# Three 130-column products per k in the narrow units, and the first stage's taps, weight low parts and gate products on VectorE

## The chip, the cores and the metric

One Trainium2 chip, all 8 cores. Each core runs the same program on its own 128 latent tokens (with a halo) and on all 256 context tokens. The metric is the device time of the slowest core in microseconds (us).

## The reference, cut to what matters

Two layers of a trunk with D = 1024: a Conformer convolution module with a gated ConvFFN behind it, then windowed attention with a ConvFFN behind it. The parts that the change touches:

```python
# layer 0, the mixer
a, gt = split(h @ w_in + b_in)                  # 1024 -> 2 x 1024  ("glu")
z = a * sigmoid(gt)
z = depthwise_conv(z, dw_w, dw_b)               # 31 taps, per channel
z = silu(layer_norm(z, ln_g, ln_b)); y = z @ w_out + b_out
# layer 1, on the core's own 128 tokens and one on each side (130 columns)
q, k, v = split(h @ w_qkv); ...; y = o @ w_o
z = depthwise_conv(h @ w_up, conv_w, conv_b)    # 3 taps, 1024 -> 2 x 2816
gate, val = split(z); y = (silu(gate) * val) @ w_down
```

## The kernel before

Everything lies transposed: channels on the 128 partitions, tokens along the free axis. A weight matrix is streamed as tiles of 1024 x 128 numbers, one tile for each "unit" of work (`plan()`). To keep fp32 accuracy with fp32r products, each operand is taken apart: the high part is a rounded copy (ScalarE, L712), the low part the difference. The low part of a weight tile is made by GpSimd (L546) or by VectorE (L1073), as the unit's `lo` says; `split(u)` is the name on each engine. Three weight buffers (`SPLIT = 3`; seven in layer 1's FFN) let the split of a unit run ahead of its products.

A wide unit (`unit`, products at L1491) makes three products for each of the 8 slices k: high weight by high input, low weight by high input, and high weight by low input, each over the unit's columns (338, 324 or 322 in one bank). A narrow unit (`narrow_unit`, L1520 and L1521) does the 130 columns of layer 1: high and low input lie side by side, and one product of 260 columns with the high weight and one of 260 columns with the low weight give four terms in two halves of a bank. VectorE adds the halves (`join_halves`, a reduce at L1343) into SBUF, and counts `narrow_out`. Narrow units are the 8 query units of qkv, the 8 of wo and the 44 of up1. Each of the 22 `down1` units makes 16 products of 256 columns (L1782) into four banks that stay open.

The order is written out by hand for each engine and every engine goes through it in order; semaphores tie them together. In layer 1's FFN the order is up1 (gate), up1 (value), down1 of two steps before, 22 times.

The first stage (glu, 16 units, with 40 tiles of the adaLN matrix between them at L1557) feeds the 31-tap convolution, one channel tile after the other (8 rounds). A round of VectorE has two chains, `even` and `odd`, of scalar_tensor_tensor instructions over 676 columns (L1193; the first of each chain is a tensor_scalar, L1195). Some of the taps of each round (`POOL_TAPS = [2, 7, 8, 8, 8, 8, 8, 10]`, 59 of 248) are made as products by ScalarE (L812) and added up by GpSimd (L614, L617); VectorE adds that sum to `odd` (L1200) and closes the round with two additions into `T` (L1207, L1208), which count `conv_done`. GpSimd also makes the gate products of each channel tile (L639, L640, and L643 for the edges) and all low parts of the glu weights (L546). ScalarE copies each unit out of PSUM (L824, L826), copies adaLN rows (L726) and makes the high parts (L712): the high part of unit u + 2 comes after the row copies of unit u - 1. When `conv_done` of the last round is there, TensorE finishes the layer norm's sums (L1594) and the cm units begin.

Of the kernel before, what the change touches and what calls it, by code (L numbers as in the profile page):

```python
# [70 lines left out]
H_SUMS_AT = [3, 2, 3, 2]  # L71
Z_RING = 8
# [7 lines left out]
POOL_TAPS = [2, 7, 8, 8, 8, 8, 8, 10]  # L80

LN_EARLY = 5

WO_SPLITS_AT = 6
TAP_LIST = [(k, t) for k in range(KT) for t in range(POOL_TAPS[k])]

# [18 lines left out]
def plan():  # L105

    units = []
    for i in range(KT):
        units += [dict(name="glu", i=i, j=j, nt=KT, out="act", lo="pool") for j in range(2)]
    for part in range(2):  # L110
        units += [dict(name="cm", n=n, part=part, nt=KT, out="act", lo="pool" if part == 0 and n < SPLIT or n % 2 else "dve") for n in range(KT)]
# [10 lines left out]
    for t in range(12):  # L122
        units.append(dict(name="qkv", t=t, nt=KT, out="narrow" if t < KT else "act", lo="pool" if t % 2 else "dve"))
    units += [dict(name="wo", n=n, nt=KT, out="narrow", lo="pool" if n % 2 else "dve") for n in range(KT)]
    for f in range(FT + 2):
        if f < FT:
            units += [dict(name="up1", f=f, j=j, nt=KT, out="narrow", lo="dve") for j in range(2)]
        if f >= 2:
            units.append(dict(name="down1", f=f - 2, nt=KT, out=None, lo="dve"))
    counts = dict(act=0, dve=0, narrow=0)  # L130
# [5 lines left out]
    for u, x in enumerate(units):  # L136
# [53 lines left out]


def adds_by(q):

    return sum(1 for _, t in TAP_LIST[:q] if t)

# [22 lines left out]
def backbone(nc, xg, xh, wstream, adastream, vec, consts, bconsts, edges, rope, out):  # L218
    with ExitStack() as ctx:
# [58 lines left out]
        pool_sum = [sb(f"pool_sum{j}", [P, CONV_N], F32, rC + 2720 * (2 + j)) for j in range(2)]  # L278
# [29 lines left out]
        u1 = [[cg[i][:, 2 * P + 160 * j:2 * P + 160 * j + NQT] for i in range(2)] for j in range(2)]  # L308
# [18 lines left out]
        def sem(name):  # L327
            return ctx.enter_context(nc.semaphore(name))
# [7 lines left out]
        unit_done, out_act, narrow_out = sem("unit_done"), sem("out_act"), sem("narrow_out")  # L336
# [6 lines left out]
        z_mul, z_ready, act_tap, pool_tap, dw_even, dw_odd, conv_done = (sem(n) for n in ("z_mul", "z_ready", "act_tap", "pool_tap", "dw_even", "dw_odd", "conv_done"))  # L343
# [41 lines left out]
        def wait_out(eng, u):  # L385

            x = UNITS[u]
            if x["out"] == "narrow":
                eng.wait_ge(narrow_out, x["out_count"])
            elif x["name"] == "up0":  # L390
                eng.wait_ge(val_tap if x["j"] else gate_tap, 2 * x["e"] + 2)
            elif x["name"] == "down0" and x["g"]:
# [3 lines left out]

        def tap_product(q):

            return (tot, inv)[q % 2][:, 0:CONV_N]

        def taps_at(u):

            k, j = u // 2 - 1, u % 2
            if k < 0:
                return range(0)
            first, n = sum(POOL_TAPS[:k]), POOL_TAPS[k]
            return range(first + n // 2 * j, first + (n if j or k == KT - 1 else n // 2))
# [129 lines left out]
        def _(pool):  # L537
# [64 lines left out]
            def taps(which):  # L602

                for q in which:
                    k, t = TAP_LIST[q]
                    if t == 0:
                        continue
                    acc = pool_sum[k % 2]
                    pool.wait_ge(act_tap, q + 1)
                    if t == 1:  # L610
                        if k >= 2:

                            pool.wait_ge(conv_done, k - 1)
                        TT(acc[:], tap_product(q - 1), tap_product(q), ALU.add).then_inc(pool_tap, 1)  # L614
                    else:
                        pool.wait_ge(pool_tap, adds_by(q))
                        TT(acc[:], acc[:], tap_product(q), ALU.add).then_inc(pool_tap, 1)  # L617

# [11 lines left out]
            for x in units_of("glu"):  # L630
                u, i = x["u"], x["i"]
                if u:
                    split(u + SPLIT - 1)
                if x["j"] == 0:
                    taps(taps_at(u))
                    continue

                wait_out(pool, u)
                TT(zp[:, i, 0:G_LAT], lin[i % 2][:, 0:G_LAT], gate[i % 2][:, 0:G_LAT], ALU.mult)  # L639
                TT(zp[:, i, ZP_C:ZP_C + CTX], lin[i % 2][:, G_LAT:G], gate[i % 2][:, G_LAT:G], ALU.mult).then_inc(z_mul, 1)  # L640
                pool.wait_ge(z_mul, i + 1)
                ends = zp[:, i, 3:545].rearrange("p (a b) -> p a b", a=2)[:, :, 0:256].rearrange("p a (c d) -> p a c d", c=2)[:, :, :, 0:HALO]
                TT(ends, ends, z_edge, ALU.mult).then_inc(z_ready, 1)  # L643
                taps(taps_at(u))
            split(2 * KT + SPLIT - 1)
            taps(taps_at(2 * KT))

# [53 lines left out]
        def _(act):  # L701
# [101 lines left out]
            def taps(which):  # L803

                for q in which:
                    k, t = TAP_LIST[q]
                    if t == 0:
                        act.wait_ge(z_ready, k + 1)
                    if q >= 2:

                        act.wait_ge(pool_tap, max(adds_by(q - 1), adds_by(q) if TAP_LIST[q - 2][1] == 0 else 1))
                    A(tap_product(q), zp[:, k, 1 + t:1 + t + CONV_N], ACT.Identity, scale=col("dw_w", k * CW + t),  # L812
                      bias=col("dw_b", k) if t == 0 else 0.0).then_inc(act_tap, 1)


            g = ADA_FIRST
            for x in units_of("glu"):
# [12 lines left out]
                taps(taps_at(u))  # L830
            ahead(2 * KT)

            for k in range(KT):
                if k == LN_EARLY:
                    taps(taps_at(2 * KT))
# [118 lines left out]
            for x in units_of("qkv"):  # L954
# [4 lines left out]
                if t >= KT:  # L959

                    act.wait_ge(qk_lo, t - 1)
                    act.wait_ge(unit_done, u + 1)
# [54 lines left out]
            for x in units_of("wo"):  # L1017
# [5 lines left out]
                wait_out(act, u)  # L1023
                A(t1[:, n], y1[:, n], ACT.Square).then_inc(squared_out, 1)
# [9 lines left out]
            for x in UNITS[AT["up1"]:]:  # L1034
# [11 lines left out]
                wait_out(act, u)  # L1046
                tap = 4 * (f + FT * j)
                A((cv if j else cg)[f % 2][:, 0:OWN], u1[j][f % 2][:, 1:1 + OWN], ACT.Identity, scale=col("cw1", tap + 1),
# [15 lines left out]
        def _(dve):  # L1064
# [113 lines left out]

            made = dict(even=0, odd=0)
            for k in range(KT):  # L1180
                begin = POOL_TAPS[k]
                chains = (("even", even, range(begin, CW, 2), dw_even), ("odd", odd, range(begin + 1, CW, 2), dw_odd))
                dve.wait_ge(z_ready, k + 1)
                for i in range(len(chains[0][2])):
                    for name, acc, ts, done in chains:
# [8 lines left out]
                        else:  # L1194
                            TS(acc[:], src, tap, 0.0, ALU.mult, ALU.add).then_inc(done, 1)  # L1195
                        made[name] += 1

                dve.wait_ge(pool_tap, adds_by(sum(POOL_TAPS[:k + 1])))
                dve.wait_ge(dw_odd, made["odd"])
                TT(odd[:], odd[:], pool_sum[k % 2][:], ALU.add).then_inc(dw_odd, 1)  # L1200
                made["odd"] += 1
# [137 lines left out]
            def join_halves(x, dst):  # L1339

                b = x["bank"]
                dve.wait_ge(unit_done, x["u"] + 1)
                nc.vector.reduce_sum(dst, PS[:, b, 0:2 * NQT].rearrange("p (a b) -> p b a", a=2), AX_X).then_inc(narrow_out, 1)  # L1343


            def rope(t):
# [8 lines left out]
                if t < KT:  # L1355
                    if t >= 2:

                        dve.wait_ge(qk_lo, t - 1)
                    join_halves(UNITS[AT["qkv"] + t], b)
# [62 lines left out]
            for x in units_of("wo"):  # L1422
# [3 lines left out]
                join_halves(x, y1[:, n])  # L1426
# [7 lines left out]
            for x in UNITS[AT["up1"]:]:  # L1434
                u, f = x["u"], x["f"]
                if x["name"] == "up1":
                    join_halves(x, u1[x["j"]][f % 2])
# [9 lines left out]
                mid, dst, done, tap = u1[j][f % 2], (cv if j else cg)[f % 2][:, 0:OWN], val_tap if j else gate_tap, 4 * (f + FT * j)  # L1447
# [25 lines left out]
        def _(pe):  # L1473
# [35 lines left out]

            def narrow_unit(x, both, fresh=()):  # L1510

                u, (w_high, w_low) = x["u"], parts_of(x["u"])
                wait_lo(pe, u)
                for before in x["before"]:
                    wait_out(pe, before)
                to = PS[:, x["bank"], 0:2 * NQT].rearrange("p (a b) -> p a b", a=2)
                for k in range(KT):
                    for wait in fresh:
                        wait(k)
                    MM(to, w_high[:, k, :], both(k), start=(k == 0), stop=False)  # L1520
# [388 lines left out]
```

## Time and profile before

| | us |
|---|---|
| median of 3 runs (1320.17 to 1327.94) | 1326.93 |
| the profiled execution, its own time | 1320.26 |
| its slowest core's span (core 6) | 1318.1 |
| the other cores' spans | 1307.6 to 1316.9 |
| busy on core 6: PE, PEld | 1096.6, 1022.4 |
| busy on core 6: DVE, ACT, POOL | 888.4, 565.3, 364.8 |
| share of the chain that ended last: PE L1491 | 39% |
| the same: DVE L1193; PE L1520, L1521, L1782 | 15%; 11% |

The span goes from the first to the last instruction of a core; the execution's own time is 2.2 us longer. PE is TensorE's matmuls, PEld its weight loads (they run beside matmuls), DVE VectorE, ACT ScalarE, POOL GpSimd, SP the queue that issues DMAs. The chain is followed back from the last instruction, at each step to what released it. The granted clock is the share of 2.4 GHz that TensorE was given.

### The profile page before, as it was taken

The numbers are of one execution on the slowest core, as the hardware profiler recorded it, in microseconds if no ns is written. First come the engines' busy times: TensorE is split into PE (matmuls) and PEld (weight loads), VectorE is DVE, ScalarE is ACT, GpSimd is POOL, SyncE is SP. The second block draws the span as 40 slices with busy tenths as digits, with TensorE's granted clock in tenths as the row PEclk, the third lists the DMA queues.
The fourth block names the chain that finished last, engine by engine and source line by source line (L and its number), as shares of the span: only waits on it lengthen the run. The fifth ranks groups of instructions, "written<-read, shape, count | busy, mean of one in ns | idle before, by whom it ended". The sixth has DMA issues, their size and how long they took to land.

```text
span 1318.1 us, 18464 instructions; the slowest of 8 cores (1307.6 to 1318.1 us)
## 1 busy us (share of the span) xinstructions
PE 1096.6 (83%) x7434; PEld 1022.4 (78%) x7434; DVE 888.4 (67%) x1174; ACT 565.3 (43%) x958; POOL 364.8 (28%) x244
## 2 busy tenths in 40 slices
PE   4599996644169779999999999999965978779997
PEld 2488876522169769999999999999964866679997
DVE  0658999999977887442154533555688553579997
ACT  2433533332076475322233312334436365466663
POOL 0638977766054740000000000000352222210000
PEclk9699997866579988888899999999987989768888
DMA  9878975510014324212212222123331150348770
GB/s 297 308 251 273 283 244 174 179 52 16 0 33 129 96 65 146 79 58 72 79 65 78 60 87 80 65 81 97 112 108 48 49 176 32 113 139 254 248 223 17
DMA packets 38180, 163.57 MB, mean 124 GB/s; under 512 B 4304, under 2 KB 5584, under 8 KB 31696
## 3 DMA queue, kind: packets, MB, share of 16 engines
q1 hardware_dynamic: 38096, 162.40, 38.9%
q8 instruction: 59, 0.97, 0.3%
q14 instruction: 25, 0.20, 0.1%
HBM read 161.86 MB, written 0.52 MB: 123 GB/s over the span
## 4 chain that ended last, share of the span: by engine, by line
PE 55%; DVE 31%; ACT 5%; issue 3%; POOL 3%; DMA 2%; SPq 1%; POOLq 0%; DVEq 0%; ACTq 0%
PE PS L1491 39%; DVE odd L1193 8%; DVE even L1193 7%; PE PS L1520 4%; PE PS L1521 4%; PE PS L1782 3%; DMA ada_slot<-adastream 2%; DVE inv L1082 2%; POOL w_lo L546 2%; ACT w_hi L712 1%; DVE h L1123 1%; PE PS L1530 1%; DVE y L1151 1%; DVE T L1131 1%; DVE a_both L1140 1%
## 5 line engine op out<-in xcount | busy, mean ns | idle before, releaser
L1491 PE MATMUL PS<-a_both,w_hi 128*128 128x324 f32 (+1 forms) x1792 | 378.7, 322 | 26.0 <-POOL w_lo L546 13.1
L1491 PEld LDWEIGHTS PS<-a_both,w_hi 128*128 128x128 f32 x1792 | 305.5, 198 | 30.3 <-POOL w_lo L546 14.4
L546 POOL TENSOR_TENSOR w_lo<-raw,w_hi 128x1024 fp32r<-128x1024 f32 x48 | 134.6, 2808 | 555.8 <-ACT w_hi L712 555.7
L1491 PE MATMUL PS<-a_both,w_lo 128*128 128x324 f32 (+1 forms) x896 | 237.0, 321 | 0.0
L1073 DVE TENSOR_TENSOR w_lo<-raw,w_hi 128x1024 fp32r<-128x1024 f32 (+1 forms) x118 | 145.2, 1231 | 96.7 <-ACT w_hi L712 96.6
L712 ACT ACTIVATE w_hi<-raw 128x1024 fp32r<-128x1024 f32 (+1 forms) x166 | 171.1, 1037 | 48.0 <-PE PS L1491 46.6
L1491 PEld LDWEIGHTS PS<-a_both,w_lo 128*128 128x128 f32 x896 | 164.1, 198 | 0.3
L1193 DVE SCALAR_TENSOR_TENSOR odd<-zp,vec_sb,odd 128x676 f32<-128x676 f32 x83 | 129.8, 1564 | 0.0
L1193 DVE SCALAR_TENSOR_TENSOR even<-zp,vec_sb,even 128x676 f32<-128x676 f32 x90 | 120.7, 1341 | 0.0
L1491 PE MATMUL PS<-z_hi,w_hi 128*128 128x322 f32 x352 | 95.3, 325 | 6.1 <-POOL w_lo L546 4.5
L1491 PE MATMUL PS<-z_hi,w_lo 128*128 128x322 f32 x352 | 94.3, 322 | 0.0
L1491 PE MATMUL PS<-z_lo,w_hi 128*128 128x322 f32 x352 | 89.5, 322 | 0.4 <-DVE z_lo L1295 0.4
L1491 PE MATMUL PS<-g_hi,w_hi 128*128 128x338 f32 x256 | 65.1, 337 | 8.5 <-ACT g_hi L742 8.5
L1491 PEld LDWEIGHTS PS<-z_hi,w_hi 128*128 128x128 f32 x352 | 65.7, 201 | 6.8 <-POOL w_lo L546 4.7
L1520 PE MATMUL PS<-n_both,w_hi 128*128 128x260 f32 x216 | 60.8, 313 | 11.9 <-POOL n_both L575 8.9
L1283 DVE SCALAR_TENSOR_TENSOR cg<-PS,vec_sb,cg 128x644 f32<-128x644 f32 (+1 forms) x26 | 20.4, 784 | 73.4 <-ACT cg L901 69.7
L1565 PEld LDWEIGHTS PS<-vec_sb,ada_row 128*128 128x128 f32 x192 | 28.4, 210 | 50.3 <-issue 47.3
L812 ACT ACTIVATE inv<-zp,vec_sb 128x676 f32<-128x676 f32 x29 | 25.4, 876 | 96.3 <-POOL pool_sum L614 60.8
L1491 PEld LDWEIGHTS PS<-z_hi,w_lo 128*128 128x128 f32 x352 | 65.7, 202 | 0.2
L1491 PEld LDWEIGHTS PS<-z_lo,w_hi 128*128 128x128 f32 x352 | 64.0, 201 | 0.7 <-DVE z_lo L1295 0.7
L1491 PE MATMUL PS<-g_hi,w_lo 128*128 128x338 f32 x256 | 62.9, 328 | 0.0
L1491 PE MATMUL PS<-g_lo,w_hi 128*128 128x338 f32 x256 | 59.2, 323 | 2.9 <-DVE g_lo L1140 2.9
(257 smaller groups left out, 2182.1 us busy)
## 6 DMA issues: line engine op xcount, KB each, us to landing
raw<-wstream SPq DMA_DIRECT2D x186, 512.0 KB, 4.2
ada_slot<-adastream SPq DMA_DIRECT2D x43, 1024.0 KB, 7.9
raw<-wstream SPq DMA_DIRECT2D x16, 448.0 KB, 3.2
ada_early<-adastream SPq DMA_DIRECT2D x5, 1024.0 KB, 21.0
xin<-xg SPq DMA_DIRECT2D x1, 2704.0 KB, 13.8
h<-xh SPq DMA_DIRECT2D x1, 2584.0 KB, 34.9
out<-y SPq DMA_DIRECT2D x4, 128.0 KB, 1.9
vec_sb<-vec SPq DMA_DIRECT2D x1, 421.5 KB, 3.2
```

The lines of the kernel that those rows point to most:

```text
L546: TT(lo[:, 0:nt], raw[:, 0:nt], hi[:, 0:nt].bitcast(F32), ALU.subtract).then_inc(lo_pool, 1)
L712: A(parts_of(u)[0][:, 0:nt], raw[:, 0:nt], ACT.Copy).then_inc(hi_ready, 1)
L812: A(tap_product(q), zp[:, k, 1 + t:1 + t + CONV_N], ACT.Identity, scale=col("dw_w", k * CW + t), bias=col("dw_b", k) if t == 0 else 0.0).t ...
L1073: TT(lo[:, 0:nt], raw[:, 0:nt], hi[:, 0:nt].bitcast(F32), ALU.subtract).then_inc(lo_dve, 1)
L1082: last = nc.vector.reciprocal(inv[:, lo:hi], tot[:, lo:hi])
L1193: STT(acc[:], src, tap, acc[:], ALU.mult, ALU.add).then_inc(done, 1)
L1283: STT(dst, PS[:, b:b + parts, 0:HALF], col("cw0", tap), dst, ALU.mult, ALU.add).then_inc(done, 1)
L1491: last = MM(PS[:, b + i, 0:n], w[:, k, :], mv(k)[:, c:c + n], start=start, stop=stop)
L1520: MM(to, w_high[:, k, :], both(k), start=(k == 0), stop=False)
L1521: last = MM(to, w_low[:, k, :], both(k), start=False, stop=(k == KT - 1))
L1565: last = MM(ada_sums(l, f, f + 1), ada_row[:, g % 2, r * P:(r + 1) * P], vec_sb[:, VEC["pick"][0]:VEC["pick"][0] + 2], start=True, stop=True)
L1782: last = MM(last_sums(n), w[:, n, :], z1_both[:, f], start=(f == 0 and part == 0 and n % 2 == 0), stop=(f == FT - 1 and part == 1), skip_g ...
```

## The change

Three parts.

1. The narrow units of qkv, wo and up1 call `unit` with one part of 130 columns: for each k high by high, low weight by high, and for the slice before it high weight by low, 24 products of 130 columns where there were 16 of 260, all summed in one place of the bank. `join_halves` is gone. For the query units ScalarE copies the bank to `rb` (with the waits that the reduce had); for wo it copies to `y1` and squares straight from PSUM; for up1 ScalarE's centre tap and VectorE's two outer taps read PSUM, and the bank is given back by the last tap (`gate_tap`, `val_tap`). In `down1` the product with the low weight covers only the high input: 8 products of 256 columns and 8 of 128.
2. All 31 taps of every round are VectorE's (with the bias in the first); ScalarE's products, GpSimd's sums and the addition at L1200 are gone.
3. The low parts of glu units 3 to 15 and of cm units 0 to 2 are made by VectorE. In round k it makes those of units 2k + 5 and 2k + 6 ahead of its fourth and eighth pair of taps, and the gate product of channel tile k + 1 ahead of the twelfth pair. Units 3 and 4 and the product of tile 0 come ahead of the first round. GpSimd has only the first three low parts and the input's.

```diff
-    for i in range(KT): units += [dict(name="glu", ..., lo="pool") for j in range(2)]
+    for i in range(KT): units += [dict(name="glu", ..., lo="pool" if 2 * i + j < SPLIT else "dve") for j in range(2)]
-            n_banks = 2 if x.get("part") is None and x["out"] != "narrow" else 1
+            n_banks = 2 if x.get("part") is None and not x.get("thin") else 1
...
+SPLITS_BETWEEN = (3, 7)
+PRODUCT_BETWEEN = 11
+            def z_product(i):
+                wait_out(dve, 2 * i + 1)
+                TT(zp[:, i, 0:G_LAT], lin[i % 2][:, 0:G_LAT], gate[i % 2][:, 0:G_LAT], ALU.mult)
+                TT(zp[:, i, ZP_C:ZP_C + CTX], lin[i % 2][:, G_LAT:G], gate[i % 2][:, G_LAT:G], ALU.mult).then_inc(z_mul, 1)
+                dve.wait_ge(z_mul, i + 1)
+                ...
+                TT(ends, ends, z_edge, ALU.mult).then_inc(z_ready, 1)
+            def between_taps(k, i):
+                if i in SPLITS_BETWEEN:
+                    u = 2 * k + SPLIT + 2 + SPLITS_BETWEEN.index(i)
+                    if u < AT["cm"] + SPLIT:
+                        split(u)
+                elif i == PRODUCT_BETWEEN and k + 1 < KT:
+                    z_product(k + 1)
+            split(SPLIT); split(SPLIT + 1); dve.wait_ge(pads_set, 1); z_product(0)
             for k in range(KT):
-                begin = POOL_TAPS[k]
-                chains = (("even", even, range(begin, CW, 2), dw_even), ("odd", odd, range(begin + 1, CW, 2), dw_odd))
+                chains = (("even", even, range(0, CW, 2), dw_even), ("odd", odd, range(1, CW, 2), dw_odd))
                 for i in range(len(chains[0][2])):
+                    between_taps(k, i)
...
-                dve.wait_ge(pool_tap, adds_by(sum(POOL_TAPS[:k + 1])))
-                TT(odd[:], odd[:], pool_sum[k % 2][:], ALU.add).then_inc(dw_odd, 1)
...
-                    narrow_unit(x, lambda k: a_both[:, :, k, Q0:Q0 + NQT], prepared(5) if t == 0 else ())
+                    unit(x, lambda k: a_hi[:, k], lambda k: a_lo[:, k], [(Q0, NQT)], prepared(5) if t == 0 else None)
...
-                    narrow_unit(x, lambda k: n_both[:, k])
+                    unit(x, lambda k: n_hi[:, k], lambda k: n_lo[:, k], [(0, NQT)])
...
-                for part, w in enumerate((w_high, w_low)):
-                    for n in range(KT):
-                        last = MM(last_sums(n), w[:, n, :], z1_both[:, f], ...)
+                for n in range(KT):
+                    MM(last_sums(n), w_high[:, n, :], z1_both[:, f], ...)
+                    last = MM(last_sums(n)[:, 0], w_low[:, n, :], z1_hi[:, f], ...)
```

## Rows read from the trace of the kernel before

**Rows 1.** Spans and mean granted TensorE clock of two cores (span, clock).
```profile
core 0: 1309.8 us, clock 0.894
...
core 6: 1318.1 us, clock 0.875
```

**Rows 2.** Stages of core 6: window, length, busy by engine, granted clock, DMA share, GB/s.
```profile
115.00:336.00 221.00, 154.34 (x1148) 126.28 (x1144) 220.02 (x154) 79.10 (x115) 160.15 (x80) 0.82 0.50 162
...
1011.00:1062.00 51.00, 45.24 (x275) 43.37 (x276) 33.63 (x72) 24.11 (x53) 12.31 (x8) 0.89 0.13 42
...
1130.00:1165.00 35.00, 18.64 (x121) 17.22 (x119) 27.04 (x45) 19.75 (x41) 14.07 (x17) 0.68 0.49 151
1165.00:1306.00 141.00, 140.17 (x1051) 140.17 (x1052) 123.96 (x236) 89.71 (x150) 0.78 (x1) 0.82 0.63 191
```

**Rows 3.** Chain of waits: first DVE product of the third and the seventh round.
```profile
166.97 2.04 DVE even L1195
...
309.64 2.01 DVE even L1195
```

**Rows 4.** Timeline of core 6, taps inside one round (start, duration, engine, line).
```profile
243.37 2.05 POOL L617 TENSOR_TENSOR pool_sum<-pool_sum,tot 128x676 f32<-128x676 f32 x1
...
243.87 2.27 DVE L1193 SCALAR_TENSOR_TENSOR even<-zp,vec_sb,even 128x676 f32<-128x676 f32 x1
...
266.43 0.91 DVE L1193 SCALAR_TENSOR_TENSOR even<-zp,vec_sb,even 128x676 f32<-128x676 f32 x1
...
267.26 0.91 DVE L1193 SCALAR_TENSOR_TENSOR odd<-zp,vec_sb,odd 128x676 f32<-128x676 f32 x1
```

**Rows 5.** Timeline, DVE, last round: its first and its last instruction.
```profile
342.27 0.57 DVE L1195 TENSOR_SCALAR even<-zp,vec_sb 128x676 f32<-128x676 f32 x1
...
360.44 0.42 DVE L1208 TENSOR_TENSOR T<-even,odd 128x256 f32<-128x256 f32 x1
```

**Rows 6.** Timeline, DVE, start of the convolution.
```profile
80.67 0.57 DVE L1195 TENSOR_SCALAR even<-zp,vec_sb 128x676 f32<-128x676 f32 x1 [15.25 <-POOL zp L643]
```

**Rows 7.** Timeline, ACT, the high parts of units 4, 5 and 6.
```profile
82.31 1.05 ACT L712 ACTIVATE w_hi<-raw 128x1024 fp32r<-128x1024 f32 x1
...
93.71 1.05 ACT L712 ACTIVATE w_hi<-raw 128x1024 fp32r<-128x1024 f32 x1
...
105.72 1.05 ACT L712 ACTIVATE w_hi<-raw 128x1024 fp32r<-128x1024 f32 x1
```

**Rows 8.** Groups by line, DVE, 500 to 905 us: the low part of a weight tile.
```profile
L1073 DVE TENSOR_TENSOR w_lo<-raw,w_hi 128x1024 fp32r<-128x1024 f32 x45 | 55.0, 1223 | 40.5 <-ACT w_hi L712 40.5
```

**Rows 9.** Timeline, PE, core 0: first products of two down1 units.
```profile
1192.20 1.11 PE L1782 MATMUL PS<-z_both,w_hi 128*128 128x256 f32 x8
...
1197.93 1.11 PE L1782 MATMUL PS<-z_both,more_hi 128*128 128x256 f32 x8
```

**Rows 10.** Timeline, PE, core 6: the same.
```profile
1192.95 1.23 PE L1782 MATMUL PS<-z_both,more_hi 128*128 128x256 f32 x8
...
1199.35 1.23 PE L1782 MATMUL PS<-z_both,w_hi 128*128 128x256 f32 x8
```

**Rows 11.** Timeline, weight loads, core 6: first and last of 40 for the halo query.
```profile
1106.86 0.19 PEld L1700 LDWEIGHTS PS<-ks,qh_hi 128*128 128x128 f32 x1
...
1111.33 0.19 PEld L1704 LDWEIGHTS PS<-ks,qh_lo 128*128 128x128 f32 x1
```

**Rows 12.** The same 40 weight loads on core 0.
```profile
1097.96 0.22 PEld L1700 LDWEIGHTS PS<-ks,qh_hi 128*128 128x128 f32 x1
...
1103.16 0.22 PEld L1704 LDWEIGHTS PS<-ks,qh_lo 128*128 128x128 f32 x1
```

**Rows 13.** Granted clock of core 6, last stretch of the layer-1 FFN.
```profile
1294.00:1306.00 12.00, 12.00 (x103) 12.00 (x102) 8.28 (x19) 5.63 (x12) 0.00 (x0) 1.00 0.01 2
```

**Rows 14.** Granted clock of two stretches of core 0.
```profile
1080.00:1104.00 24.00, 20.95 (x149) 17.80 (x150) 9.58 (x31) 12.04 (x35) 5.58 (x7) 0.81 0.00 1
1170.00:1292.00 122.00, 118.20 (x971) 116.38 (x970) 116.94 (x221) 82.67 (x139) 0.00 (x0) 1.00 0.68 212
```

More of the change, by code:

```diff
@@ L108, in plan @@
     for i in range(KT):
-        units += [dict(name="glu", i=i, j=j, nt=KT, out="act", lo="pool") for j in range(2)]
+        units += [dict(name="glu", i=i, j=j, nt=KT, out="act", lo="pool" if 2 * i + j < SPLIT else "dve") for j in range(2)]
     for part in range(2):
-        units += [dict(name="cm", n=n, part=part, nt=KT, out="act", lo="pool" if part == 0 and n < SPLIT or n % 2 else "dve") for n in range(KT)]
+        units += [dict(name="cm", n=n, part=part, nt=KT, out="act", lo="pool" if n % 2 and (part or n >= SPLIT) else "dve") for n in range(KT)]
     done = 0
@@ L122, in plan @@
     for t in range(12):
-        units.append(dict(name="qkv", t=t, nt=KT, out="narrow" if t < KT else "act", lo="pool" if t % 2 else "dve"))
-    units += [dict(name="wo", n=n, nt=KT, out="narrow", lo="pool" if n % 2 else "dve") for n in range(KT)]
+        units.append(dict(name="qkv", t=t, nt=KT, out="act", thin=t < KT, lo="pool" if t % 2 else "dve"))
+    units += [dict(name="wo", n=n, nt=KT, out="act", thin=True, lo="pool" if n % 2 else "dve") for n in range(KT)]
     for f in range(FT + 2):
         if f < FT:
-            units += [dict(name="up1", f=f, j=j, nt=KT, out="narrow", lo="dve") for j in range(2)]
+            units += [dict(name="up1", f=f, j=j, nt=KT, out="dve", thin=True, lo="dve") for j in range(2)]
         if f >= 2:
             units.append(dict(name="down1", f=f - 2, nt=KT, out=None, lo="dve"))
-    counts = dict(act=0, dve=0, narrow=0)
+    counts = dict(act=0, dve=0)
     lo_counts = dict(dve=0, pool=0)
@@ L600, in beside @@
                     join_step(x, step)
[L602 to L617, printed above, removed]
             nc.gpsimd.memset(silu_c[:], 0.0)
@@ L629, in _ @@
                 low(first_norm, k)
[L630 to L646, printed above, removed]
             def ln_scale(part):
@@ L1446, in _ @@
                 j = x["j"]
[L1447 removed]
+                mid, dst, done, tap = PS[:, x["bank"]], (cv if j else cg)[f % 2][:, 0:OWN], val_tap if j else gate_tap, 4 * (f + FT * j)
                 dve.wait_ge(centre1, 2 * f + j + 1)
@@ L1508, in unit @@
                     last.then_inc(unit_done, 1)
[L1510 to L1520, printed above, removed]
-                    last = MM(to, w_low[:, k, :], both(k), start=False, stop=(k == KT - 1))
-                last.then_inc(unit_done, 1)
             def ones_sum(tile, waits, w, bank, sem_, n=KT):
@@ L1766, in _ @@
             for x in units_of("wo"):
-                narrow_unit(x, lambda k: n_both[:, k], [lambda k: pe.wait_ge(o_lo, k + 1)] if x["n"] == 0 else ())
+                unit(x, lambda k: n_hi[:, k], lambda k: n_lo[:, k], [(0, NQT)],
+                     (lambda k: pe.wait_ge(o_hi, k + 1), lambda k: pe.wait_ge(o_lo, k + 1)) if x["n"] == 0 else None)
             post_sum(own_join)
```

77 lines of the change are left out of this document (23 added, 54 removed).

## The prediction

> **What bounds the kernel now.** First the cores: core 6 ends last at 1318.1 us with a mean granted clock of 0.875, core 0 is 8.3 us shorter at 0.894 [rows 1]. So the clock alone moves the result by more than half a per cent, and every price of TensorE is wanted at two clocks. Then the windows by stage on core 6 [rows 2]. In 115 to 336 us VectorE is busy for 220 of 221 us, beside 160 us of GpSimd, while TensorE has 154: the convolution is bound by VectorE. In 1165 to 1306 us (layer 1's FFN) TensorE's matmuls and its weight loads both fill 140.2 of 141 us, VectorE 124: bound by TensorE. The two stages between are mixed: qkv (1011 to 1062) has TensorE busy for 45 of 51 us, wo and the join behind it (1130 to 1165) for 18.6 of 35.
>
> Next, the inside of the convolution. Rounds three to six take (309.64 - 166.97) / 4 = 35.7 us each [rows 3]. The timeline shows why: a tap of VectorE that runs beside a sum of GpSimd takes 2.27 us, one alone starts 0.83 us after the one before it [rows 4]. Last, the weight loads, as each product has its own: a period of the FFN (48 products) is 1197.93 - 1192.20 = 5.73 us on core 0, 0.1194 us a product [rows 9], and 1199.35 - 1192.95 = 6.40 us on core 6, 0.1333 us [rows 10]. Core 0 had the full clock (2.4 GHz) there [rows 14], core 6 a mean of 0.82 [rows 2].
>
> **The convolution (parts 2 and 3 of the change).** The last round before has no GpSimd work beside it: 21 taps and three additions in 360.86 - 342.27 = 18.6 us [rows 5]. With 31 taps, ten more at 0.833 [rows 4], less the addition of `pool_sum` (estimate 0.85, between the two closing additions' forms [rows 5] and a tap), a round of taps alone is 26.1 us. A low part of 1024 columns takes VectorE 1.22 [rows 8], two of them 2.45. The gate product on VectorE is in no row; its three instructions have 420, 256 and 60 columns, and 0.42 us for an addition of 256 columns [rows 5] puts it between 0.9 and 1.5; I take 1.1. A round with all of it: 29.6 us.
>
> The first round starts later. VectorE now wants the low part of unit 4 before the first gate product, and its high part ends at 82.31 + 1.05 = 83.4 [rows 7]; with 1.22 and 1.1 the first tap is at 85.7, where it was at 80.67 [rows 6]. Three pairs of taps later (4.3 us: 90.0) it wants the low part of unit 5, whose high part is ready at 94.0 (93.71 + 1.05, less the tap of 0.75 that ScalarE no longer makes ahead of it) [rows 7]; four pairs on (6.7 us) that of unit 6, ready at 106.0. So it stands for 4 us twice. The round: 94.0 + 1.2 + 6.7 = 101.9, then 106.0 + 1.2 + 6.7 = 113.9, the product 1.1, nine taps 7.5, closing 1.0: 123.5. From then on the high parts are ahead of it: they come every 12 us [rows 7], so unit 7's at about 118, and it is wanted at 127.8. TensorE falls behind VectorE instead: round k brings two low parts in 29.6 us, where its two units with their adaLN tiles need some 24 (twice the 12 us between high parts [rows 7]). It is not late for a gate product: that of tile k + 1 needs unit 2k + 3, whose low part came in round k - 1. Behind a waiting low part stand only VectorE's taps and the loads of SP, which wait for the low part three units back, with the adaLN tiles behind them; a low part two units ahead of its use leaves them over 10 us.
>
> End: 123.5 + 6 x 29.6 + 26.1 (the last round has neither low parts nor a product) = 327.2, against 360.9 [rows 5]. That is **-33 us**, and what follows (layer norm, cm) starts on `conv_done` as before. Bounds: 0.9 instead of 1.5 for the product and 1.13 for a low part give -36; if TensorE or ScalarE held VectorE up by 2 us in every round, -19. ScalarE and GpSimd lose their taps, which hid behind VectorE and bring nothing of their own but the end of the contention.
>
> **The narrow units (part 1).** 260 columns become 130, and 16 products become 24. What does a product of 130 columns cost? The nearest row is the halo query: 40 loads and products in fives of 256, 256, 128, 2 and 2 columns. On core 6 they come at (1111.33 - 1106.86) / 39 = 0.1146 us [rows 11], on core 0 at (1103.16 - 1097.96) / 39 = 0.1333 [rows 12], where the granted clock was 0.81 [rows 14]. Products of 2 columns cost nearly what those of 260 do: the load of 128 fp32 columns sets the pace, not the columns. Taking the two of 256 out at 0.1194 leaves (5 x 0.1146 - 2 x 0.1194) / 3 = 0.112 for a small one. So 130 columns: 0.112 to 0.1146 at the full clock (I take 0.112), 0.1333 at 0.81, where both kinds cost the same.
>
> A rule on paper says otherwise. The Trainium skill, "TensorE: Matmul & The Clock Gate", section "Back-to-back issue gap", gives some 81 ns a product for 128 columns with a load each. By it a narrow unit would not be dearer than before; the halo rows, with 115 ns for 2 columns, speak against it.
>
> Layer 1's FFN: a period has 48 products of 130 columns, 8 of 256 and 8 of 128, 64 instead of 48. Full clock: 56 x 0.112 + 8 x 0.1194 = 7.23 us against 5.73, times 22 = +33. At 0.81: 64 x 0.1333 = 8.53 against 6.40, times 22 = +47. On core 6 the low clock let go before 1294 us [rows 13], so about 125 us of the stage had it. If that much has it again: 3.5 us for the first 16 products at the half clock as now, 125 us for 937, and the other 455 of 1408 at 0.112 (51 us) make 179.5 against 141: **+38**. VectorE loses the two reduces of a period (it was busy for 124 of 141 us) and ScalarE and the three weight tiles of a period fit into 7.2 us as they did into 5.73; the taps from PSUM keep their count. A bank is held until its last tap, but four are used in turn, two periods. None of this is late.
>
> wo: eight units of 24 instead of 16 products: 2.7 us against 1.9 each at the full clock, 3.2 against 2.1 at 0.81. But the stage has 16 us without a product in 35 [rows 2], in part waits for low parts that longer units hide. Between 0 and +8.5; I take **+3**, as the units stand in one row and the join waits for the last. qkv: the same numbers for eight units, but VectorE's rope work and the fourth join stand between them; longer units cost up to +6, the eight reduces that leave VectorE are worth up to -4. I take **0**.
>
> Sum: -33 + 38 + 3 + 0 = +8 on the profiled execution, 1320.3 to 1328. The profile is 6.7 us faster than the median of 1326.9, and the long low-clock stretch that I carry over is in part what made a slow core slow, so of the 6.7 I add half: **1331 us**.
>
> **The rivals.** *Full clock in the FFN.* With 130 columns a product, TensorE's array works half as densely, and the low clock may stay away. Then core 6 has 160 us against 141 (+19) and the other cores +33 on shorter spans: core 5-like cores, 3 us ahead of core 6, come out last, at 1315 - 33 + 33 + 3. Time: 1326.9 - 3 = 1325. For: core 0 had it before [rows 14]. Against: on core 0 the low clock also held in attention, where products are sparse [rows 14].
>
> *Low clock through the whole FFN, wo and qkv: slower.* All 1408 products of the slowest core at 0.1333 make 188 to 189 us, +48, wo +5, qkv +3: 1326.9 - 33 + 56 - 4 (it was partly so before) = 1346. It decides from about 170 us of low clock on; core 6 had it for about 125 us of this stage before.
>
> *The half clock.* 130 columns in 0.112 us are few; if the clock fell to 1.2 GHz in the FFN, a product would take twice 0.112 (an estimate from [rows 11]), the stage 22 x 64 x 0.224 = 315 us: 1327 - 33 + 174 = 1468. Against: the halo query kept its pace for 4.5 us with 644 columns in 0.573 us, as sparse as this.
>
> *Small products are cheap.* If 130 columns took 81 ns, a period would be 56 x 0.081 + 8 x 0.1194 = 5.5 us, 5 us less over the stage: 1326.9 - 33 - 5 = 1289. That is the time by the rule of the page named above.
>
> *The convolution gives less.* If VectorE stands in every round as in the first, for a high part or a unit, it gains 15 instead of 33: 1349. The change would then not do what its order is written for. Against: the spare 6 us of TensorE in each round.
>
> **How the numbers follow.** Forecast (low clock for about 125 us, 1331) 45%; full clock (1325) 25%; low clock throughout (1346) 14%; half clock 5%; cheap small products (1289) 7%; a poorer convolution (1349) 4%. A difference of 1% (13 us: under 1313.7 or over 1340.2) is about what a measurement can tell from none. Faster by more: the 7%, and 6 of the 25 for a convolution at -36 with a quiet clock: 0.13. Slower by more: 12 of the 14, the 5 and 4, and 6 of the forecast's 45: 0.27. Within: 0.60. The range has 1309 below (full clock, the best convolution, a small loss in wo: 1325 - 3 - 13 for the spread of the clock) and 1351 above; it leaves out the half clock, the cheap products and some of the ends.
>
> **What would show it.** VectorE's taps at 0.83 us throughout, rounds of 29 to 30 us, two waits of 4 us for ScalarE in the first, the end near 327 us. In the FFN, weight loads at 0.112 us at the full clock and 0.133 at 0.81, periods of 7.2 or 8.5 us, TensorE without gaps, VectorE under 75% busy. Wrong: small products under 0.1 us, gaps of TensorE that wait for a tap's bank or a low part, taps of 2.2 us with GpSimd idle, or convolution rounds over 32 us.

## The result, and the profile after

The changed kernel takes 1471.25 us (median; 1468.46 to 1491.59), the kernel before 1328.11 in the same rounds: a ratio of 1.1082 [1.1046, 1.1118], 143 us slower. The forecast was 1331 us with a range up to 1351; what came is the rival called the half clock (1468 us, 5%). In the profiled execution cores 4 to 7 are 1% longer than cores 0 to 3, from stages ahead of wo, so lengths are compared on core 0.

The page of the profile after, of core 4: busy time by engine, the granted clock in 40 slices, and a group of products of the narrow units (count, busy, mean ns of one).

```profile
PE 1297.5 (88%) x7914; PEld 1229.9 (84%) x7914; DVE 824.6 (56%) x1205; ACT 525.8 (36%) x915; POOL 177.2 (12%) x153
...
PEclk9799987756897888999999999867895555555556
...
L1424 PE MATMUL PS<-n_both,w_hi 128*128 128x130 f32 x432 | 138.4, 415 | 9.6 <-POOL n_both L552 8.9
```

Beside core 6 of the kernel before, TensorE is busy for 201 us more, VectorE for 64 less, and GpSimd for half as long. The line of the clock tells where to look: the last ten slices of 36.7 us, which are wo and layer 1's FFN, show fives and a last six. Spans and mean clocks of two cores:

```profile
core 0: 1450.6 us, clock 0.816
...
core 4: 1469.4 us, clock 0.788
```

Before, core 0 had 0.894 and core 6 had 0.875 [rows 1]. The windows by stage (length, PE, PEld, DVE, ACT, POOL, granted clock, DMA share, GB/s), of core 0:

```profile
115.00:336.00 221.00, 156.22 (x1168) 130.14 (x1160) 215.17 (x285) 40.25 (x66) 0.00 (x0) 0.84 0.50 163
...
1110.00:1160.00 50.00, 36.39 (x168) 35.60 (x167) 23.28 (x42) 20.82 (x45) 8.64 (x15) 0.50 0.30 95
1160.00:1440.00 280.00, 279.26 (x1319) 279.11 (x1318) 104.61 (x183) 85.84 (x140) 0.00 (x0) 0.51 0.28 91
```

and of core 4:

```profile
1160.00:1440.00 280.00, 280.00 (x1313) 280.00 (x1313) 106.58 (x184) 89.00 (x143) 0.00 (x0) 0.50 0.28 95
```

0.50 is the lower of the two levels, 1.2 GHz, for 280 us in which TensorE and its weight loads never stand. VectorE is busy for 38% of the stage, so nothing but TensorE bounds it. The chain of core 4 gives the size:

```profile
1100.52 41.21 PE PS L1424 x192
...
1303.58 10.24 PE PS L1424 x48
1317.24 10.24 PE PS L1424 x48
```

A period (48 products of 130 columns here, 16 of down1 before the next) is 1317.24 - 1303.58 = 13.66 us (13.65 on core 0), 0.2133 us for each of 64 products; it was 5.73 or 6.40 us for 48 [rows 9, 10]. The eight units of wo take 41.2 us, 5.15 each.

On core 0 the whole difference can be laid out. Before, its span was 1309.8 [rows 1]; in that trace layer 1's FFN runs from its first product at 1160.81 to 1298.5, 137.7 us. After, the span is 1450.6 and the stage runs from 1140.68 to 1439.3, 298.6 us. So the stage brings +160.9 and its start -20.1, together the +140.8 of the spans. From the first product of wo to the first of the FFN it is 41.1 us before (1119.71 to 1160.81) and 59.2 after (1081.48 to 1140.68): +18.1. At wo's first product core 0 was thus 38.2 us ahead. The end of the convolution makes 32.0 of them (328.8 against 360.8); where the other 6.2 come from isn't shown, but the attention ahead of wo had 0.81 before [rows 14] and 1.00 after.

The low clock ends before the stage does. Its last three down1 units follow one another without a narrow unit between them, so their products have 256 and 128 columns in turn; they start at 1430.87, and inside them the clock rises (core 0):

```profile
1430.00:1436.50 6.50, 6.50 (x33) 6.50 (x32) 1.29 (x4) 2.25 (x4) 0.00 (x0) 0.50 0.01 4
1436.80:1439.20 2.40, 2.40 (x22) 2.31 (x21) 0.00 (x0) 0.00 (x0) 0.00 (x0) 1.00 0.00 0
```

There a pair of products goes from 0.43 to 0.23 us. That is why the stage takes 298.6 us and not 22 periods of 13.65 (300.3).

The convolution did nearly what was forecast. VectorE's timeline after, core 4 (start, duration; in brackets the idle time before and who ended it):

```profile
85.45 0.59 DVE L1112 TENSOR_TENSOR zp<-lin,gate 128x420 f32<-128x420 f32 x1
85.96 0.42 DVE L1113 TENSOR_TENSOR zp<-lin,gate 128x256 f32<-128x256 f32 x1
86.41 0.22 DVE L1116 TENSOR_TENSOR zp<-zp,edge 128x60 f32<-128x60 f32 x1
86.67 0.63 DVE L1147 TENSOR_SCALAR even<-zp,vec_sb 128x676 f32<-128x676 f32 x1
...
94.86 1.23 DVE L1003 TENSOR_TENSOR w_lo<-raw,w_hi 128x1024 fp32r<-128x1024 f32 x1 [3.75 <-ACT w_hi L654]
...
106.97 1.23 DVE L1003 TENSOR_TENSOR w_lo<-raw,w_hi 128x1024 fp32r<-128x1024 f32 x1 [4.21 <-ACT w_hi L654]
...
124.63 0.63 DVE L1147 TENSOR_SCALAR even<-zp,vec_sb 128x676 f32<-128x676 f32 x1
...
324.25 0.92 DVE L1145 SCALAR_TENSOR_TENSOR even<-zp,vec_sb,even 128x676 f32<-128x676 f32 x1
325.08 0.92 DVE L1145 SCALAR_TENSOR_TENSOR odd<-zp,vec_sb,odd 128x676 f32<-128x676 f32 x1
...
329.08 0.42 DVE L1156 TENSOR_TENSOR T<-even,odd 128x256 f32<-128x256 f32 x1
```

These answer to [rows 4 to 6]. A tap starts 0.83 us after the one before it everywhere, the two waits of the first round are 3.75 and 4.21 us, and the end is at 329.5 (360.9 on core 6 before).

### The profile page after: what moved, and what is told of

The parts are those of the page before. It is cut to its first block, busy times and chain, and to the rows that moved or that the text cites. A ratio compares the mean times of both kernels' runs of the same rounds, so it can differ in the third digit from the quotient of the medians.

```text
span 1469.4 us, 19250 instructions; the slowest of 8 cores (1449.6 to 1469.4 us)
## 1 busy us (share of the span) xinstructions
PE 1297.5 (88%) x7914; PEld 1229.9 (84%) x7914; DVE 824.6 (56%) x1205; ACT 525.8 (36%) x915; POOL 177.2 (12%) x153
## 4 chain that ended last, share of the span: by engine, by line
PE 66%; DVE 25%; ACT 4%; DMA 2%; issue 2%; SPq 1%; POOL 1%; POOLq 0%; DVEq 0%; ACTq 0%
PE PS L1424 56%; DVE even L1145 6%; DVE odd L1145 6%; PE PS L1701 4%; DMA ada_slot<-adastream 2%; DVE inv L1012 1%; DVE w_lo L1003 1%; PE PS L1702 1%; PE PS L1449 1%; ACT w_hi L654 1%; DVE a_both L1070 1%; DVE T L1061 1%; DVE h L1053 1%; DVE y L1081 1%; PE PS L1476 1%
## 5 line engine op out<-in xcount | busy, mean ns | idle before, releaser
L1424 PE MATMUL PS<-a_both,w_hi 128*128 128x324 f32 (+2 forms) x1920 | 421.5, 329 | 23.7 <-POOL w_lo L523 11.5
L1424 PE MATMUL PS<-a_both,w_lo 128*128 128x324 f32 (+2 forms) x960 | 264.4, 328 | 0.0
L1424 PE MATMUL PS<-n_both,w_hi 128*128 128x130 f32 x432 | 138.4, 415 | 9.6 <-POOL n_both L552 8.9
L523 POOL TENSOR_TENSOR w_lo<-raw,w_hi 128x1024 fp32r<-128x1024 f32 x32 | 77.2, 2419 | 556.0 <-ACT w_hi L654 555.9
L1424 PE MATMUL PS<-n_both,more_hi 128*128 128x130 f32 x400 | 128.7, 415 | 0.0
L1424 PEld LDWEIGHTS PS<-n_both,w_hi 128*128 128x128 f32 x432 | 119.5, 333 | 10.0 <-POOL n_both L552 9.2
L1424 PEld LDWEIGHTS PS<-n_both,more_hi 128*128 128x128 f32 x400 | 111.0, 333 | 0.0
L1424 PE MATMUL PS<-n_both,w_lo 128*128 128x130 f32 x216 | 89.6, 415 | 0.0
L1424 PE MATMUL PS<-n_both,more_lo 128*128 128x130 f32 x200 | 83.0, 415 | 0.0
L1424 PEld LDWEIGHTS PS<-n_both,w_lo 128*128 128x128 f32 x216 | 71.9, 333 | 0.0
```

The costliest lines, as they stand in the source:

```text
L523: TT(lo[:, 0:nt], raw[:, 0:nt], hi[:, 0:nt].bitcast(F32), ALU.subtract).then_inc(lo_pool, 1)
L1424: last = MM(PS[:, b + i, 0:n], w[:, k, :], mv(k)[:, c:c + n], start=start, stop=stop)
```

## The experiments

The theory: with 130 columns behind every load of 128, the stage gets 1.2 GHz, at which every product takes twice as long. The rivals: the 24 loads or the order of the new unit are slow in themselves; the taps that read PSUM disturb TensorE; down1's new products do it; or the clock is lost in an earlier stage and carried on.

**One part at a time.** `e1_conv_only` has parts 2 and 3 of the change on the kernel before, with `narrow_unit`, `join_halves` and `down1` as they were:

```diff
-POOL_TAPS = [2, 7, 8, 8, 8, 8, 8, 10]
+SPLITS_BETWEEN = (3, 7)
+PRODUCT_BETWEEN = 11
```

> Parts 2 and 3 of the change alone (taps, low parts and gate products on VectorE); the narrow units as before. Theory (the low granted clock comes from the narrow products alone): layer 1's FFN keeps its granted clock of 0.81 to 1.00 and its 5.73 to 6.40 us a period; the convolution ends near 327 us instead of 361: 1328 - 34 = 1294 us, 1285 to 1302. Rival (the loss has a share from the convolution part, say a clock that comes back later): over 1310 us.

Measured: 1275.66 us against 1308.12 on that chip, ratio 0.9754 [0.9715, 0.9794]. The times expected of the first four runs count from 1328 us; the kernel before took 1308 on this chip, so it is the ratios that can be compared (1294 of 1328 is 0.974). The same kernel in five rounds:

> The convolution-only kernel again, as the measure for the next one on the same chip: ratio 0.975 to the kernel before.

1276.18 against 1309.08: 0.9749 [0.9736, 0.9763], 32.9 us faster. `e2_narrow_only` has part 1 alone, with the convolution of before:

```diff
-                    narrow_unit(x, lambda k: n_both[:, k])
+                    unit(x, lambda k: n_hi[:, k], lambda k: n_lo[:, k], [(0, NQT)])
```

> Part 1 alone (three products of 130 columns, ScalarE's copies, the smaller down1); the convolution as before. Theory: the granted clock is 0.50 through layer 1's FFN, a product takes 0.214 us, a period 13.7 us, and the time is the change's plus the 34 us of the convolution: 1471 + 34 = 1505 us, 1495 to 1515. Rival (the half clock needs both parts): 1360 to 1375, the FFN at 7.2 to 8.5 us a period.

1487.93 against 1308.12: 1.136 [1.1331, 1.139], 180 us slower. The windows of layer 1's FFN, first of the convolution alone (core 0), then of the narrow units alone (core 1):

```profile
1119.00:1245.00 126.00, 124.77 (x1008) 123.11 (x1006) 115.83 (x221) 84.98 (x142) 0.00 (x0) 0.98 0.74 212
```

```profile
1190.00:1460.00 270.00, 270.00 (x1268) 270.00 (x1267) 103.75 (x178) 84.45 (x137) 0.00 (x0) 0.50 0.29 96
```

The parts add up (-0.025 and +0.136 make 1.111, measured 1.108), and the low clock comes with part 1 alone. Part 1 is to blame, but this doesn't yet tell its 24 loads from its columns.

**The same loads, twice the columns.** `e3_pad260` is the changed kernel; only the moving operand and the place in the bank differ. Each of the 24 products takes 260 columns (high and low input side by side) into three places of 130. The middle one gets just the sum that the changed kernel has, and all readers take that; the outer two are computed and unused. Order, loads and the taps from PSUM stay, and the waits too, but for one on the low input, which comes some products earlier in the first unit of qkv and of wo.

```diff
+                    if both:
+                        at = 0 if mv is lo else NQT
+                        to = PS[:, b, at:at + 2 * NQT].rearrange("p (a b) -> p a b", a=2)
+                        return MM(to, w[:, k, :], both(k), start=start, stop=stop, skip_group_check=True)
```

> The changed kernel with its 24 products a narrow unit, but each of 260 columns instead of 130: the other half of the input runs along and lands beside the result, unused. Same loads, same waits, same readers of PSUM. Theory (too few columns for each weight load let the clock fall): the FFN has a clock of 0.81 to 1.00 again, products every 0.119 to 0.133 us, a period of 7.6 to 8.5 us, 1328 - 34 + 41 to 47 + some 5 for wo and qkv = 1340 to 1346 us, although each product does twice the work; 1330 to 1355. Rival (the clock falls for the 24 loads a unit, for the reads of PSUM, or for the waits): 0.50 as before, 1471 us or more.

1306.73 against 1308.12: 0.9984 [0.9963, 1.0004]. Twice the columns, and the kernel takes a tenth less than the changed one (0.9984 against 1.1082). Windows of the FFN on core 0 and core 6, then TensorE's timeline at the start of the stage on core 0 (x2: two products in one line):

```profile
1130.00:1290.00 160.00, 160.00 (x1355) 160.00 (x1353) 108.68 (x191) 90.61 (x149) 0.00 (x0) 1.00 0.52 162
...
1130.00:1290.00 160.00, 160.00 (x1325) 160.00 (x1324) 106.59 (x184) 89.15 (x143) 0.00 (x0) 0.97 0.53 166
```

```profile
1124.84 0.58 PE L1426 MATMUL PS<-n_both,w_hi 128*128 128x260 f32 x1 [8.91 <-POOL n_both L552]
1125.22 0.42 PE L1426 MATMUL PS<-n_both,w_lo 128*128 128x260 f32 x1
1125.44 0.42 PE L1426 MATMUL PS<-n_both,w_hi 128*128 128x260 f32 x1
...
1128.23 0.28 PE L1426 MATMUL PS<-n_both,w_lo 128*128 128x260 f32 x1
1128.35 0.40 PE L1426 MATMUL PS<-n_both,w_hi 128*128 128x260 f32 x2
1128.58 0.28 PE L1426 MATMUL PS<-n_both,w_lo 128*128 128x260 f32 x1
```

The stage begins at 1.2 GHz, after 8.9 us in which TensorE stood (0.22 us from product to product), and from 1128 on has 2.4 GHz (0.12 us). With 130 columns it begins in the same way and doesn't get there before the last down1 units. The stage runs from 1124.84 to 1293.1 on core 0, 168.3 us against 298.6, and wo's 192 products are 25.84 us in the chain against 40.96. The loads, the order and the taps from PSUM are the same in both, so they are not the cause. In `e1_conv_only` the stage is 137.7 us long (1118.49 to 1256.2), in this kernel 30.6 more.

The ratio is below what was expected: 1340 to 1346 us of 1328 would be 1.009 to 1.014. Most of that lies in this stage, for which 41 to 47 us more were counted; the 41 take every period of the kernel before at 5.73 us, which was too little, as the account of the prediction shows below.

**Which stages.** `e4_up1_old` is the changed kernel with up1 and down1 as before; qkv and wo keep three products of 130.

```diff
-                    unit(x, lambda k: n_hi[:, k], lambda k: n_lo[:, k], [(0, NQT)])
+                    narrow_unit(x, lambda k: n_both[:, k])
```

> The changed kernel, but up1 and down1 of layer 1's FFN as before (two products of 260 columns, the reduce); qkv and wo keep three of 130. Theory (the clock follows the columns of the stage itself): the FFN is back at 0.81 to 1.00 and 5.73 to 6.40 us a period, and what is left over the convolution-only kernel is the price of qkv and wo: 5 to 15 us, so 1300 to 1310 us. Rival (the clock falls in wo and stays down in whatever comes behind it): a period of 48 x 0.217 = 10.4 us, near 1395 us.

1294.35, ratio 0.9893 [0.9853, 0.9932]: 18.7 us over `e1_conv_only` on the same chip (whose four runs spread from 1271.7 to 1280.9), the price of qkv and wo. Windows of wo and of the FFN on core 6:

```profile
1082.00:1140.00 58.00, 47.14 (x256) 46.25 (x252) 20.65 (x44) 22.59 (x56) 11.98 (x13) 0.52 0.25 82
1146.00:1272.00 126.00, 124.82 (x1015) 123.10 (x1013) 117.75 (x224) 86.41 (x143) 0.00 (x0) 0.99 0.72 209
```

wo alone is at 1.2 GHz; the FFN behind it, with 260 columns again, is at 2.4. `e9_up1_130` is the opposite: `e3_pad260` with up1's products at 130 columns and those of qkv and wo at 260.

```diff
-                    unit(x, lambda k: n_hi[:, k], lambda k: n_lo[:, k], [(0, NQT)], both=lambda k: n_both[:, k])
+                    unit(x, lambda k: n_hi[:, k], lambda k: n_lo[:, k], [(0, NQT)])
```

> The changed kernel with qkv and wo padded to 260 columns a product, as in e3, and up1 left at 130. Theory (130 columns a load lose the clock by themselves): the FFN begins with a granted clock over 0.5 and falls to 0.50 within the first periods; time that of the change less what qkv and wo cost at 130 columns: 1471 / 1328 gives 1.108, less 19 us + 10 us of padding, ratio 1.09 to 1.105. Rival (a stage that starts at the full clock keeps it, and the change lost it in wo): the FFN at 7.2 us a period, ratio near 1.0.

1440.26, ratio 1.1003 [1.0983, 1.1024]. The FFN on core 5, in two windows:

```profile
1138.00:1200.00 62.00, 62.00 (x292) 62.00 (x292) 24.23 (x43) 19.87 (x33) 0.00 (x0) 0.50 0.33 104
1200.00:1410.00 210.00, 210.00 (x987) 210.00 (x986) 81.62 (x139) 66.08 (x106) 0.00 (x0) 0.50 0.28 93
```

So nothing is carried on from wo: each stage gets the clock of its own products. The stage doesn't begin above the low clock and fall, as had been expected: it starts there, after 8.9 us in which TensorE stood, as in every kernel here, and stays until its last down1 units. The narrow products of up1 alone are worth (1.1003 - 0.9984) x 1308 = 133 us; the stage is 299.0 us long on core 5 (1128.50 to 1427.5), and 169.4 on the same core of `e3_pad260` (1120.32 to 1289.7).

**Does one narrow product spoil it?** `e7_down1` is `e1_conv_only` with the change's down1 (8 products of 256 and 8 of 128 columns).

```diff
-                for part, w in enumerate((w_high, w_low)):
+                    MM(last_sums(n), w_high[:, n, :], z1_both[:, f], ...)
+                    last = MM(last_sums(n)[:, 0], w_low[:, n, :], z1_hi[:, f], ...)
```

> The convolution-only kernel with the change's down1 alone (8 products of 256 and 8 of 128 columns). Theory: 16 of 48 products of a period lose a quarter of their columns, the clock holds, 8 x 0.007 us a period are gained: e1 less 1 us, ratio 0.975. Rival (any product of 128 columns costs the clock): a period over 6.4 us, over 1290 us.

Ratio 0.9755 [0.9713, 0.9796], that of `e1_conv_only`: down1, which leaves out low by low in the same way as the change, neither gains nor costs. `e6_260_130` does the same to the narrow units: 260 columns with the high weight, 130 with the low one. As in the change, the term low by low is left out.

```diff
-                    last = MM(to, w_low[:, k, :], both(k), start=False, stop=(k == KT - 1))
+                    last = MM(to[:, 0], w_low[:, k, :], both(k)[:, 0], start=False, stop=(k == KT - 1), ...)
```

> The convolution-only kernel with narrow units of one product of 260 columns and one of 130 for each k (low weight by high input only), the reduce kept; down1 as before. Theory (columns for each load keep the clock): 195 columns a load on the mean, between the 130 that lost the clock and the 260 that kept it. If it keeps the clock, the load sets the pace, a period is 5.6 us instead of 5.73 and the time that of e1 less 0 to 3 us. If it loses it, a period is 48 x 0.215 = 10.3 us, e1 plus 100 us. I expect that it keeps it, 1275 us, with less confidence than the rest.

Ratio 0.9713 [0.9654, 0.9772], which can't be told from `e1_conv_only`. TensorE in the middle of the FFN, core 0:

```profile
1199.71 0.34 PE L1465 MATMUL PS<-n_both,more_hi 128*128 128x260 f32 x1
1199.88 0.22 PE L1466 MATMUL PS<-n_both,more_lo 128*128 128x130 f32 x1
1199.94 0.33 PE L1465 MATMUL PS<-n_both,more_hi 128*128 128x260 f32 x1
...
1202.49 0.33 PE L1465 MATMUL PS<-n_both,more_hi 128*128 128x260 f32 x1
```

Twelve pairs in 2.78 us, 0.116 us a product at 2.4 GHz, where two of 260 columns have 0.119: half the columns of every second product take 3% off the price. The clock stays (0.98 over 1120 to 1245). So a narrow product as such doesn't cost the clock; a stage of nothing wider (but for down1's eight in 64) did.

The stage got no shorter, though: 138.9 us on core 0 against 137.7 in `e1_conv_only`. Its windows and two down1 units on core 0 show why:

```profile
1184.00:1245.00 61.00, 57.81 (x481) 56.52 (x479) 58.77 (x110) 42.36 (x70) 0.00 (x0) 1.00 0.65 208
```

```profile
1184.88 1.19 PE L1727 MATMUL PS<-z_both,more_hi 128*128 128x256 f32 x8 [0.33 <-DVE z_both L1240]
...
1190.99 1.18 PE L1727 MATMUL PS<-z_both,w_hi 128*128 128x256 f32 x8 [0.29 <-DVE z_both L1240]
```

A period is 6.1 us, each down1 waits for what VectorE writes, and VectorE is busy for 58.77 of 61 us. In this part of the stage VectorE sets the pace, and cheaper products bring nothing.

**A better version.** `e5_first_round` is `e1_conv_only` with the low parts of the first round ahead of its sixth and thirteenth pair of taps, when their high parts are there.

```diff
+FIRST_SPLITS = (5, 12)
...
+                at = SPLITS_BETWEEN if k else FIRST_SPLITS
```

> The convolution-only kernel (e1), with the first round's two low parts ahead of the sixth and thirteenth pair of taps instead of the fourth and eighth. Theory (VectorE stood twice for 4 us for ScalarE's high parts in the first round, and nothing else started later): the convolution ends 7 to 8 us earlier, 1276 - 8 = 1268 us on the chip where e1 took 1276 (ratio 0.970). Rival (the later low parts only move the wait to TensorE and to the later rounds): as e1, ratio 0.975.

Ratio 0.9673 [0.9634, 0.9713]. The first wait is 0.42 us, the second is gone, and the convolution ends at 320.7 on core 0 and 320.8 on core 6, against 328.4 and 330.1 in `e1_conv_only`. VectorE's timeline on core 6:

```profile
93.39 1.23 DVE L1001 TENSOR_TENSOR w_lo<-raw,w_hi 128x1024 fp32r<-128x1024 f32 x1 [0.42 <-ACT w_hi L656]
...
320.41 0.42 DVE L1155 TENSOR_TENSOR T<-even,odd 128x256 f32<-128x256 f32 x1
```

`e8_best` adds the 260 and 130 columns of `e6_260_130` to it.

> The convolution-only kernel with both gains: the first round's later low parts (e5) and one product of 260 and one of 130 columns in the narrow units (e6). Theory (they lie in different stages and add up): 0.8 and 0.4% under e1, ratio 0.963 to 0.967 to the kernel before. Rival (the second is noise, or costs clock once the rest is shorter): 0.967 or over, as e5 alone.

Ratio 0.9701 [0.9687, 0.9716] beside 0.9749 [0.9736, 0.9763] for `e1b_conv_only` on the same chip. That is half a per cent from both edits together, less than was expected, and within what its rival allowed (0.967 or over). The traces of the two say where it comes from. On core 0 the convolution ends at 320.8 against 328.3, 7.5 us earlier; wo starts 7.1 and the FFN 5.4 us earlier; the FFN takes 137.6 us against 137.1, and the span is 5.1 us shorter (over the eight cores the convolution ends 5.2 to 8.1 us earlier, and the spans are 0.2 to 10.6 shorter). So the gain is that of the first round, and the narrower products add nothing, as VectorE sets the pace of the FFN's later part. It beats both kernels, by 3% and by 12%.

## Why the prediction was wrong, point by point

**The convolution, -33: right.** The end moved from 360.9 to 329.5 (-31.4; 327.2 was forecast), and parts 2 and 3 alone give 32.9 us. The first tap is at 86.7 (85.7), the two waits are 3.75 and 4.21 us (4 each), the first round ends at 124.6 (123.5), a round is (154.40 - 124.63) = 29.8 us (29.6), the gate product 1.2 (1.1). The rival of a poorer convolution is out: no later round has a wait of the first's size.

**The price of a product of 130 columns: the step that failed.** The forecast took it at the two clocks that the trace of before showed in the stage, 1.00 and 0.81: 0.112 and 0.133 us, +38 for the stage. It was 0.2133 us, +161 on core 0. What was wrong is to carry the clock of the old products over to new ones with half the columns. The granted clock isn't a property of the stage; it changed with the products, as `e3_pad260` against the changed kernel shows.

At 2.4 GHz the price was right (the rows give 0.111 for a small product, taken as 0.112). The changed kernel has it in qkv, where some query units ran at the full clock (core 0; starts 43 products apart):

```profile
928.60:938.20 9.60, 8.81 (x76) 8.50 (x74) 8.88 (x9) 3.18 (x5) 4.67 (x4) 1.00 0.64 205
```

```profile
933.05 0.27 PE L1424 MATMUL PS<-a_both,w_hi 128*128 128x130 f32 x1
...
937.85 0.27 PE L1424 MATMUL PS<-a_both,w_lo 128*128 128x130 f32 x1
```

(937.85 - 933.05) / 43 = 0.112 us. The +33 for the stage at this clock was too much all the same, as it takes 5.73 us for each of the 22 periods before. On core 0 before, the later ones have 6.10 (first products of two down1 units):

```profile
1244.57 1.19 PE L1782 MATMUL PS<-z_both,w_hi 128*128 128x256 f32 x8
...
1250.67 1.19 PE L1782 MATMUL PS<-z_both,more_hi 128*128 128x256 f32 x8
```

VectorE is busy for 48.3 of 50 us there (1235 to 1285), and TensorE waits 3.6 us for it ahead of the last down1. So the stage was 137.7 us long and not 22 x 5.73 = 126, and at the full clock the change would have cost some 22 x 7.23 - 137.7 = 21 us (an estimate; no run had 130 columns at that clock for the whole stage). With 260 columns a product the forecast's way of counting gives 22 x (64 x 0.119 - 5.73) = 42, and 30.6 were measured: near the 33, but by luck. The rival of the full clock has a slip beside it: 1315 - 33 + 33 + 3 = 1318 is level with core 6's 1318.1 before, which gives 1327 and not 1325.

**The evidence against the half clock.** "The halo query kept its pace for 4.5 us" [rows 11, 12] was true and no evidence: it is a short stretch that began at a higher clock. The changed kernel has the counterpart, TensorE at the start of wo on core 0:

```profile
1077.81 2.96 PE L1669 MATMUL PS<-pT,v_sb 4*64 4x4 f32 x76
1081.48 0.30 PE L1424 MATMUL PS<-n_both,w_hi 128*128 128x130 f32 x1 [0.72 <-ACT n_both L945]
1081.62 0.27 PE L1424 MATMUL PS<-n_both,w_lo 128*128 128x130 f32 x1
1081.73 0.38 PE L1424 MATMUL PS<-n_both,w_hi 128*128 128x130 f32 x1
1081.90 0.42 PE L1424 MATMUL PS<-n_both,w_lo 128*128 128x130 f32 x1
1082.12 0.63 PE L1424 MATMUL PS<-n_both,w_hi 128*128 128x130 f32 x2
```

The first products are 0.11 to 0.17 us apart, as in the halo query; from 1081.9 on they are 0.21 apart, to the last of the 192. The granted clock of the 21 us before them, attention with products as small as those of the halo query, was 1.00:

```profile
1060.00:1081.00 21.00, 18.52 (x217) 15.03 (x217) 5.10 (x18) 9.60 (x29) 3.90 (x5) 1.00 0.01 2
```

A row of 4.5 us could not tell what 280 us of 130 columns a load would do. The trace of before had a better row, and the forecast used it only as "3.5 us for the first 16 products": the FFN starts at 1.2 GHz in every kernel, so the question was not whether 130 columns would lose the clock, but whether they would win it.

The Trainium skill, "TensorE: Matmul & The Clock Gate", section "HAM oscillation — how this bites in real kernels", ties the low clock inside a kernel to gaps in which TensorE waits between bursts. The start of the stage at 1.2 GHz, after 8.9 us without work, agrees. The 280 us of core 4 at 0.50 have no gap at all, so for this stream the measurement says otherwise.

**wo and qkv, +3 and 0: too small for the same reason.** Together +18.7 by the medians (`e4_up1_old`). In the profiled executions the FFN starts 19 to 24 us later than in `e1_conv_only`, core by core; up to 5.8 of that are there by wo's first product, and from there to the FFN core 0 takes 18.4 more. In qkv four of the changed kernel's eight query units were at the low clock too on core 0 (0.50 over 962 to 987, 0.215 us a product). With 260 columns (`e3_pad260`) the FFN of core 0 starts 6.4 us later than in `e1_conv_only` (1124.84 against 1118.49), within the bounds given, +8.5 for wo and +6 for qkv.

**The level of 0.81,** on which the forecast differed from its first rival, played no part: with 130 columns the stage is at 0.50 or 0.51.

**The rivals.** The half clock had the mechanism and nearly the time, 1468 against 1471, by two errors that cancel: 315 us for the stage at 0.224 a product (298.6 at 0.2133), and nothing for wo. Its 5% was the mistake. The full clock and the low clock throughout fall with the forecast's step. Cheap small products: no, 0.112 at the full clock. Off the stage's clock, the other signs came as written: no gap of TensorE, no wait for a tap's bank, VectorE under 75% busy.

## What to carry to other kernels

Before narrowing what streams behind each weight load, ask which clock the stage will get, and look for a stretch of the same products as long as the stage: a few microseconds that begin at the full clock don't show it. Here 9.6 us of nearly nothing but 130 columns ran at 2.4 GHz in qkv, and 280 us at 1.2 in the FFN. Where loads set the pace, columns are nearly free (0.119 us for 260, 0.116 for 260 and 130 in turn), so fewer loads gain and fewer columns don't; unused columns may even pay, as in the run with twice the columns, which took a tenth less. Check too that the engine you relieve sets the pace over the whole stage: here VectorE took over in its later part. A change of several parts should be timed in parts: here 33 us of gain lay under 180 of loss.

## What the runs showed of the hardware that was not expected

- A stream of fp32 loads and products of 130 columns (with down1's eight of 256 in every 64) stayed at 1.2 GHz for 280 us without any gap, on all eight cores; 256 and 128 columns in turn went to 2.4 GHz at its end (1436.8 on core 0); with 260 columns behind each load it began at 0.22 us a product, went to 0.12 (1128 on core 0 of the run with twice the columns) and stayed there; 260 and 130 in turn stayed at 2.4 GHz as well.
- At either clock the load sets the pace: 0.217 us for 260 columns (1125.22 to 1127.82, twelve starts, core 0 of the same run) and 0.2133 for 130 at 1.2 GHz, 0.119 for 260 and 0.112 for 130 at 2.4 GHz. The Trainium skill, "TensorE: Matmul & The Clock Gate", section "LDWEIGHTS (loading the stationary operand)", has 1 ns for 1.2 columns, 107 ns for these 128. At 2.4 GHz the rows come near it; at 1.2 GHz they are twice that, so the load slows with the clock.
- `MATMUL` durations in the profile overlap: 0.41 us for one of 130 columns whose next one starts 0.21 later. The price of a product is the distance between starts.
